# Two products of 136 columns with the same weights become one of 272 in a Toeplitz convolution

## The edit

Both halves' products with the first Toeplitz block are issued as one, onto 272 columns of the bank; the product with the second block then adds to the upper 136 columns, and the four products with the states follow as before. An f32 product is recorded as two instructions.

```diff
-                    for jh in range(2):
-                        to = out_ps[:, g % 2, jh * NC:(jh + 1) * NC]
-                        nc.tensor.matmul(to, toep[:, Q % 2, g % QG, 0:P], u[:, jh, g], start=True, stop=False)
-                        if jh:
-                            nc.tensor.matmul(to, toep[:, Q % 2, g % QG, P:2 * P], u[:, 0, g], start=False, stop=False)
+                    both = out_ps[:, g % 2, 0:2 * NC]
+                    nc.tensor.matmul(both, toep[:, Q % 2, g % QG, 0:P], u[:, :, g], start=True, stop=False, skip_group_check=True)
+                    nc.tensor.matmul(both[:, NC:2 * NC], toep[:, Q % 2, g % QG, P:2 * P], u[:, 0, g], start=False, stop=False, skip_group_check=True)
+                    for jh in range(2):
                         for part in range(2):
-                            ins = nc.tensor.matmul(to, outm[rows, q // 2 % 2, part, q % 2, 1 + 8 * jh:9 + 8 * jh].rearrange("p k h -> p (k h)"),
-                                                   ha[rows, part, q], start=False, stop=part == 1)
+                            ins = nc.tensor.matmul(both[:, jh * NC:(jh + 1) * NC],
+                                                   outm[rows, q // 2 % 2, part, q % 2, 1 + 8 * jh:9 + 8 * jh].rearrange("p k h -> p (k h)"),
+                                                   ha[rows, part, q], start=False, stop=part == 1, skip_group_check=True)
                     ins.then_inc(out_mm, 1)
```

## The computation

```python
# S5 mixer: 32 groups of 16 channels, 64 complex states per group
a_bar = jnp.exp(A * dt)
bu = jnp.einsum('gph,bsgh->bsgp', b_bar, uf.astype(jnp.complex64))
bu = bu.at[:, 0].add(a_bar * h0)
_, h = lax.associative_scan(combine, (a_seq, bu), axis=1)
y = jnp.einsum('ghp,bsgp->bsgh', cm, h).real + d_skip.astype(f32) * uf
y = jax.nn.gelu(y.reshape(B, S, D_SSM))
```

## Baseline

| | before |
|---|---|
| median of 3 runs | 2825.08 us |
| profiled execution | 2829.32 us |
| its span | 2827.5 us |
| mean granted clock of TensorE | 0.973 |
| TensorE busy, whole span | 2658.8 us (94%) |
| weight loads busy (they overlap) | 2331.7 us (82%) |
| VectorE busy | 1429.4 us (51%) |
| ScalarE busy | 986.3 us (35%) |
| instructions | 36176 |

### Profiler output for the unedited kernel

How to read it: one execution, slowest core, us unless ns; L and a number is a source line. 1 busy time by engine, 2 the same in 40 slices (tenths; PEclk the granted TensorE clock), 3 DMA queues, 4 the chain that set the end, 5 groups by cost and what they waited for, 6 DMA issues and landing times. The chain is left out here.

```text
span 2827.5 us, 36176 instructions
## 1 busy us (share of the span) xinstructions
PE 2658.8 (94%) x14103; PEld 2331.7 (82%) x14103; DVE 1429.4 (51%) x2275; ACT 986.3 (35%) x1816; POOL 91.3 (3%) x197
## 2 busy tenths in 40 slices
PE   7998896999899899799799999999989999999998
PEld 7887564888789877588699999999978888888887
DVE  5873472432411455366576666667744444544444
ACT  4331222332322344343365555656632112221211
POOL 0003000000000000000000000000000000000001
PEclk9999998999999999899999999999999999999999
DMA  5444985344443544478954574384373333633222
GB/s 164 126 137 134 263 214 159 135 175 168 143 155 94 183 133 144 162 289 289 324 174 140 166 235 136 120 268 145 117 249 90 105 90 105 208 93 96 79 82 67
DMA packets 374773, 449.49 MB, mean 159 GB/s; under 512 B 83789, under 2 KB 315533, under 8 KB 372236
## 3 DMA queue, kind: packets, MB, share of 16 engines
q1 hardware_dynamic: 349852, 424.85, 47.1%
q0 software_dynamic: 4736, 13.11, 1.5%
q10 hardware_dynamic: 20016, 9.21, 1.1%
HBM read 295.16 MB, written 151.94 MB: 158 GB/s over the span
## 5 line engine op out<-in xcount | busy, mean ns | idle before, releaser
L2906 DVE TENSOR_TENSOR s_xs<-s_xs,s_ps_acc 128x1024 f32<-128x1024 f32 x136 | 165.9, 1221 | 390.1 <-PE s_ps_acc L83 390.1
L81 PE MATMUL banks<-s_ops,s_w 128*128 128x384 f32 (+1 forms) x960 | 314.0, 327 | 11.7 <-DVE s_part L2620 8.0
L82 PE MATMUL banks<-s_ops,s_w 128*128 128x384 f32 (+1 forms) x960 | 313.3, 326 | 0.0
L83 PE MATMUL banks<-s_ops,s_w 128*128 128x384 f32 (+1 forms) x960 | 313.2, 326 | 0.0
L81 PE MATMUL s_ps_acc<-s_w,s_a_halves 128*128 128x512 f32 x728 | 283.8, 390 | 0.0
L83 PE MATMUL s_ps_acc<-s_w,s_a_halves 128*128 128x512 f32 x728 | 283.7, 390 | 0.0
L82 PE MATMUL s_ps_acc<-s_w,s_a_halves 128*128 128x512 f32 x728 | 283.7, 390 | 0.0
L81 PEld LDWEIGHTS banks<-s_ops,s_w 128*128 128x128 f32 x960 | 180.7, 188 | 13.5 <-issue 11.5
L82 PEld LDWEIGHTS banks<-s_ops,s_w 128*128 128x128 f32 x960 | 180.8, 188 | 0.0
L83 PEld LDWEIGHTS banks<-s_ops,s_w 128*128 128x128 f32 x960 | 180.7, 188 | 0.0
L82 PEld LDWEIGHTS s_ps_acc<-s_w,s_a_halves 128*128 128x128 f32 x728 | 137.0, 188 | 28.6
(11 more groups left out here) (406 smaller groups left out, 5973.0 us busy)
## 6 DMA issues: line engine op xcount, KB each, us to landing
ahead_up_raw<-in_w_up_dram SPq DMA_DIRECT2D x96, 512.0 KB, 5.0
ahead_down_raw<-in_w_down_dram SPq DMA_DIRECT2D x64, 512.0 KB, 3.7
scr_h<-s_hs SPq DMA_DIRECT2D x16, 1792.0 KB, 7.2
scr_a<-s_c SPq DMA_DIRECT2D x32, 768.0 KB, 4.3
s_a<-scr_a SPq DMA_DIRECT2D x48, 512.0 KB, 5.0
s_x<-in_x_prompt_dram SPq DMA_DIRECT2D x32, 512.0 KB, 4.8
s_ops<-scr_h SPq DMA_DIRECT2D x20, 768.0 KB, 10.4
scr_a<-s_c SPq DMA_DIRECT2D x16, 640.0 KB, 3.2
```

The lines of the kernel that those rows point to most:

```text
L81: nc.tensor.matmul(out, w_hi, x_hi, start=first, stop=False, skip_group_check=onto)
L82: nc.tensor.matmul(out, w_hi, x_lo, start=False, stop=False, skip_group_check=onto)
L83: return nc.tensor.matmul(out, w_lo, x_hi, start=False, stop=last, skip_group_check=onto)
L2906: nc.vector.tensor_tensor(xs[:, slot], xs[:, slot], acc[:, u.bank(e)].rearrange("p a n -> p (a n)"), ALU.add).then_inc(sum_ok, 1)
```

## Expected

TensorE was taken as nearly always busy but not the only bound, VectorE setting the pace for groups 12 to 20. 22 groups x 0.10 = 2.2 us off 2825.1 gave 2822.9 us, range 2820.0 to 2825.8.

## On the chip

The edit hardly moved the run time (-0.21%).

| | before | after |
|---|---|---|
| median | 2825.71 us (17 runs, 2820.76 to 2830.02) | 2821.20 us (17 runs, 2814.34 to 2823.77) |
| profiled execution, its span | 2829.32, 2827.5 us | 2814.34, 2812.5 us |
| mean granted clock | 0.973 | 0.976 |
| TensorE busy | 2658.8 us | 2640.7 us |
| weight loads busy | 2331.7 us | 2320.2 us |

The ratio of after to before is 0.9979 (of the runs' means; the medians are 4.5 us apart, 0.9984), 95% interval 0.9970 to 0.9987: about 6 us less, by the interval 3.7 to 8.5 us. The profiled execution of after is the fastest of its 17 runs, so the 15 us between the two spans is more than the change brings; the stages have to be compared one by one.

The account below looks back on a forecast made before the run.

Parts of the forecast that it names:

- What an instruction costs: Output loop, TensorE: 136 columns start 0.165 us apart, 272 take about 0.28 us; a fixed 0.05 us each.
- Nothing else is added: Output loop: same columns stream, the PSUM write and the activation reading both halves stay; no further cost.
- term of 0.10 us per group: Output loop: two instructions fewer per group save 0.10 us, 3.2 us for 32 groups.
- What lies on the path: Groups 12 to 20: VectorE works without a gap to 415.7 us; savings only lengthen TensorE's wait, by 0.9 us.
- Group 8's share: Group 8's 0.1 us is lost: its following pool product comes 0.06 us after VectorE frees it.
- The 22 groups left: Output loop groups whose saving reaches the path: 22 x 0.10 = 2.2 us.
- the waits before the injections: Second batch of injections: waits for weights follow a transfer queue TensorE itself releases, and move with it.
- The way to a slower kernel: Here or later: longer waits bring two more low-clock stretches, about 2.5 us each, giving 2827.9 us; slower 0.03.
- the likeliest case: Whole kernel: 2822.9 us; within 0.2% of before given 0.93, faster by more 0.04.

Follow-up runs that it names:

- a second comparison: The changed kernel run once more, unaltered, against runs of the kernel before taken beside it: ratio 0.9987 (0.9976 to 0.9997).

## Looking back

### Why the prediction was wrong

The main cause of the measured outcome (a group is one pass of the changed loop, 32 in all): the reordered products make TensorE switch between contractions of 128 and 64 rows twice per group instead of four times. A switch costs 0.20 us, so a group saves 0.40 us (2.89 us to 2.49 us), 12.8 us for 32 groups; 5.8 and 8.4 us of it came through in the stage in two traces, and the kernel took 2821.2 us instead of 2825.7 us, a ratio of 0.9979 (0.9970 to 0.9987), in a second comparison 0.9987 (0.9976 to 0.9997). The merging that gives the change its name saves nothing.

**What an instruction costs (wrong).** The prediction took 0.165 us for an instruction of 136 columns and 0.28 us for one of 272, a fixed 0.05 us each that merging pays once. The first was an average over four instructions, the second lay between averages over two of 256 and two of 288 columns, and each of these rows contained slow intervals of a switch. Away from a switch an instruction of 136 columns takes 0.116 us, one of 272 takes 0.23 us: no fixed part is seen, and merging saves nothing. With the merged product but the old order a group took 2.89 us and the kernel 1.0009 (1.0000 to 1.0017) of before; with the old instructions but the new order (a kernel whose sums are not those of before) a group took 2.50 us and the kernel 0.9970 (0.9958 to 0.9982). With every contraction at 128 and the old order (a kernel that sums the states of two groups) a group took 2.10 us.

**"Nothing else is added" (the step that failed).** The diff moves the second block's product ahead of the lower half's state products. The prediction read the merging and passed over the move, which is where all of the gain came from: of its term of 0.10 us per group the merging brought nothing, and the move, put at nothing, 0.40 us. The Trainium skill states a rule that bears on it, in TensorEngine Tiling (Array Packing), section Key Properties: "Changing tiling mode (not just tile) drains the TensorE". The traces fit it, with 0.20 us per change here, if a product of 64 rows counts as another mode than one of 128; that a drain is what fills those 0.20 us no run shows. The Trainium skill's TensorE: Matmul & The Clock Gate says in its section Why this matters for your kernels that a single product with a contraction of 32 takes as long as one of 128. No run here has 32 rows; at 64 and at 128 rows the time is the same, 0.116 us.

**What lies on the path (right).** Groups 12 to 20 were to give nothing, as VectorE works without a gap from window 3 to window 5 (its inputs for the pool products, with the states between them): this stretch took 41.31 us before (374.44 to 415.75) and 41.30 us after (369.69 to 410.99). TensorE's waits in it were to grow by 0.9 us, though, and fell from 5.1 to 3.9 us: what it saved went into slower products, at the low clock level behind the wait of 2.72 us. Group 8's share is lost too, as forecast, for VectorE frees its pool product only then: this product and that of the last injection before it both came 3.57 us earlier. The 22 groups left would give 22 x 0.40 = 8.8 us at the right size.

**From 8.8 to 5.8 us (not foreseen).** Faster products made TensorE run into ScalarE, and ScalarE was waiting for stores to land: 6.72 us for the transposed keys ahead of TensorE's wait at 315 us, 7.10 us for the pooled rows ahead of that at 418 us. Groups 0 to 11 brought 3.74 us instead of 4.4, with the new wait of 0.87 us at 315 us among them; the waits before the injections, which were to move with TensorE unchanged, were 1.1 us shorter, but over eight traces they came to anything from 4.7 to 8.2 us. Group 21 took 0.27 us longer instead of 0.4 us less, for the new wait of 2.92 us; before, low clock had cost 2.3 us at that place. Groups 22 to 31 brought 2.28 us instead of 4.0, as the clock was at its low level for some 3.5 us after that wait. Together 3.74 + 0.01 - 0.27 + 2.28 = 5.76 us. In the second trace the wait at group 21 was 1.91 us, the clock stayed up, and 3.76 - 0.04 + 0.73 + 3.99 = 8.44 us came through.

**The way to a slower kernel (half right).** Longer waits were to lower the clock in more places. The clock did fall in one place more, at groups 16 and 21 instead of at 20, but the first lies where VectorE sets the pace, and the second cost 1.7 us, not 5, while the 2.3 us at group 20 were gone. In the second trace of the changed kernel only the first was there.

**The time.** 2822.9 us was the likeliest case, 2.2 us under the time before; measured were 2821.2 us and a ratio that puts the gain at 3.7 to 8.5 us, about 6 us. That 2821.2 us lies inside the stated range of 2820.0 to 2825.8 us is luck: the saving that was counted on measured nothing, and one that was not counted took its place. Whether the gain is below 0.2%, which was given 0.93, stays undecided: the ratio puts it at 0.21% with an interval of 0.13 to 0.30%. The stages behind took between 2355.9 and 2365.5 us over eight traces, and the changed kernel itself both of these: run to run they move by more than the change saves. The reason for these jumps is open.

### What to carry to other kernels

Count how often a loop of short products changes its contraction between 128 and 64 rows, and put those of one height together; here one change cost as much as 1.7 instructions of 136 columns. Where another engine sets the pace, as in 9 of the 32 groups here, this brings nothing. Do not take the cost of one instruction from a merged row: subtract single starts, since an average over a few instructions spreads a switch over them as if each had a fixed cost. And before adding up savings per iteration, walk the other engines' unbroken chains, which gave the right count of iterations here.

### What the runs showed of the hardware

- A change of the contraction between 128 and 64 rows costs TensorE about 0.20 us at full clock with f32 products of 136 columns, in two parts: the interval across the change from 128 to 64 was 0.209 us and the next 0.220 us, against 0.116 us otherwise. With all contractions at 128 both were gone.
- Weight loads recorded at 0.19 us each are hidden behind f32 instructions that start 0.116 us apart.
- Waits of 2.72 and 2.92 us were followed by the low clock level (512 columns four times in 3.62 and 3.55 us), waits of 1.14 and 1.91 us by full clock (1.88 us). The length of the wait alone does not decide it: in the changed kernel with VectorE's third batch of states moved ahead of window 3 a wait of 1.83 us was followed by low clock too (two instructions of the pool product recorded at 1.33 us instead of 0.75).
- One kernel's trace differed from another of itself by 9.6 us behind the stage that was changed.
